# The head of a two-block transformer kernel: input and first two projections by blocks of 256 features

## The diff under test

The input comes in four DMAs of 256 features each, and behind each of them the matching quarters of the first two weight chunks (q0 and k0), with a semaphore for each block. Blocks 0, 1 and 2 are turned first, block 3 in the midst of the products. ScalarE and VectorE work by blocks: two tiles of the input, two quarter chunks, two tiles of squares. q0 and k0 run side by side, two feature tiles of one and then of the other. The sums for the norm go into v0 (`token_major`), and the second chunk after them (q1) is split before the inverse of the RMS. The small vectors are fetched by the sync engine behind the input; the rotation tables and the mask wait for the last block of the input. The TensorE makes 6 + 10 + 10 products of 128 columns whose result nobody reads in its first waits, and ScalarE loads its table for Copy early.

```diff
@@ make_plan
-        pl.unit(("xt", k), "d")
+        pl.aside(("xt", k), "d", 2 + k % 2)
@@ block.sync
-            for r in range(NT):
-                sp.dma_start(XIN[:, r, :], a["x"][0].rearrange("(i r) d -> r i d", r=NT)[r]).then_inc(x_in, 16)
+            for f in range(4):
+                feats = slice(f * CW, (f + 1) * CW)
+                sp.dma_start(XIN[:, :, feats], a["x"][0][:, feats].rearrange("(i r) d -> i r d", r=NT)
+                             ).then_inc(x_in[f], 16)
+                for c in range(2):
+                    sp.dma_start(slot(WS, c, KD, CW)[:, 2 * f:2 * f + 2, :],
+                                 chunk_source(pl.chunks[c][0])[:, 2 * f:2 * f + 2, :]).then_inc(first_in[f], 16)
+            (the DMAs of the small vectors but the first, which ScalarE issued before)
...
-            c = 0
+            c = 2
@@ block.gpsimd
+            pool.wait_ge(x_in[3], 16)
             pool.dma_start(TAB, a["rotation"]).then_inc(tabs_in, 16)
@@ TensorE
-            def token_major(key):
+            def token_major(key, norm=None):
...
                 for k in range(KD):
+                    if norm and k == 2:
+                        norm_sum(norm, KD)
+                    if norm and k == 4:
+                        norm_spread(norm)
...
-            pe.wait_ge(x_in, 16 * NT)
-            for j in range(4):
-                key = ("xt", j)
-                take_pair(key)
+            def idle_products(n):
+                for _ in range(n):
+                    nc.tensor.matmul(bank(3)[:, 0:P], IDN[:, :], ONES[:, :], start=True, stop=True, skip_group_check=True)
+            def input_turned(f):
+                key = ("xt", f)
+                pe.wait_ge(x_in[f], 16)
+                if f == 1:
+                    pe.wait_ge(small_dve, 1)
+                if f >= 2:
+                    pe.wait_ge(dve_out, pl.dve_out["xt", f - 2])
                 for m in range(2):
                     for r in range(NT):
                         last = nc.tensor.transpose(pair(key)[:, m, r * P:(r + 1) * P],
-                                                   XIN[:, r, (2 * j + m) * P:(2 * j + m + 1) * P], IDN[:, :])
+                                                   XIN[:, r, (2 * f + m) * P:(2 * f + m + 1) * P], IDN[:, :])
                 last.then_inc(acc_ready, 1)
+            def first_step(c, k):
+                key = pl.chunks[c][0]
+                pe.wait_ge(lo_done, pl.lo[("x", 0), k])
+                if k < 6:
+                    pe.wait_ge(first_lo, k // 2 * 2 + c + 1)
+                else:
+                    weights(c)
+                for m in range(2):
+                    part = slice(m * P, (m + 1) * P)
+                    last = three(pair(key)[:, m, :], slot(WH, c, KD, CW)[:, k, part], slot(WL, c, KD, CW)[:, k, part],
+                                 UH[:, k, :], UL[:, k, :], k == 0, k == KD - 1)
+                if k == KD - 1:
+                    last.then_inc(acc_ready, 1)
+            def vectors_turned():
+                (two transposes of the small vectors, and the product of the bias table)
+            idle_products(6)
+            input_turned(0)
+            input_turned(1)
+            idle_products(10)
+            input_turned(2)
+            idle_products(10)
+            for k, turn in ((0, None), (2, 3), (4, None), (6, None)):
+                if k == 6:
+                    vectors_turned()
+                for c in range(2):
+                    first_step(c, k)
+                    first_step(c, k + 1)
+                    if c == 0 and turn:
+                        input_turned(turn)
@@ ScalarE, layer 0
+            table(ACT.Copy)
-                    for k in range(KD):
-                        hi_of_gained(("x", L), k, (dve_out, pl.dve_out["xt", k // 2]))
-                        if k == 3:
-                            hi_of_chunk(0)
-                    hi_of_chunk(1)
+                    for f in range(4):
+                        for k in (2 * f, 2 * f + 1):
+                            hi_of_gained(("x", L), k, (dve_out, pl.dve_out["xt", f]))
+                        act.wait_ge(first_in[f], 32)
+                        for c in range(2):
+                            nc.scalar.activation(first_part(WH, c, f), first_part(WS, c, f), ACT.Copy
+                                                 ).then_inc(first_hi if f < 3 else w_hi, 1)
+                        squares(("x", L), lambda k: X[:, k, :], (2 * f, 2 * f + 1))
...
                 hi_of_chunk(c0 + 2)
+                if L == 0:
+                    hi_of_chunk(c0 + 3)
                 rms(("x", L), D)
@@ VectorE, layer 0
+                    for f in range(4):
+                        key = ("xt", f)
+                        ready(key)
+                        nc.vector.tensor_copy(X[:, 2 * f:2 * f + 2, :], pair(key)).then_inc(dve_out, 1)
+                        for k in (2 * f, 2 * f + 1):
+                            lo_of_gained(("x", L), k)
+                        for c in range(2):
+                            if f < 3:
+                                dve.wait_ge(first_hi, 2 * f + c + 1)
+                            else:
+                                dve.wait_ge(w_hi, c + 1)
+                            tt(first_part(WL, c, f), first_part(WS, c, f), first_part(WH, c, f).bitcast(F32),
+                               ALU.subtract).then_inc(first_lo if f < 3 else w_split, 1)
+                        add_squares(("x", L), 2 * f, 2 * f + 2)
                     vectors()
                     bias_rows()
...
+                if L == 0:
+                    lo_of_chunk(c0 + 2)
+                    lo_of_chunk(c0 + 3)
                 inverse(("x", L))
...
-                        if hh == 1 or i > 0:
+                        if hh == 1 or i > (L == 0):
                             lo_of_chunk(pl.chunk[key] + 2)
```

More of the change, by code:

```diff
@@ L499, in pair @@
             return bank(2 * pl.pair[key], 2).rearrange("p (a b) -> p a b", a=2)
-        x_in = sem("x_in")
+        x_in = [sem(f"x_in{f}") for f in range(4)]
+        first_in = [sem(f"first_in{f}") for f in range(4)]
+        first_hi = sem("first_hi")
+        first_lo = sem("first_lo")
         identity_in = sem("identity_in")
@@ L618, in chunk_source, with landing, first_part @@
             }[kind](*key[1:])
+        def landing(c):
+            return 16 * (c // 2)
+        def first_part(t, c, f):
+            return slot(t, c, KD, CW)[:, 2 * f:2 * f + 2, :]
         def slot(t, c, kt, n):
@@ L776, in _ @@
         def _(sp):
-            for r in range(NT):
-                sp.dma_start(XIN[:, r, :], a["x"][0].rearrange("(i r) d -> r i d", r=NT)[r]).then_inc(x_in, 16)
+            for f in range(4):
[5 more added lines that the diff above has]
+                                 chunk_source(pl.chunks[c][0])[:, 2 * f:2 * f + 2, :]).then_inc(first_in[f], 16)
+            at_row = VECTORS[0][1]
+            n_dma = 0
+            for name, n in VECTORS[1:]:
+                src = a[name]
+                src = src.rearrange("(k p) -> k p", p=P) if len(src.shape) == 1 else (
+                    src.rearrange("l (k p) -> (l k) p", p=P) if len(src.shape) == 2
+                    else src.rearrange("l t (k p) -> (l t k) p", p=P))
+                done = 0
+                while done < n:
+                    r = at_row % P
+                    m = min(n - done, P - r)
+                    sp.dma_start(ROWS[r:r + m, at_row // P, :], src[done:done + m, :]).then_inc(consts_in, 16)
+                    n_dma += 1
+                    done += m
+                    at_row += m
+            assert n_dma == vector_dmas
             def load(c, src):
                 key, kt, n, _ = pl.chunks[c]
-                if c >= 2:
-                    sp.wait_ge(w_split, c - 1)
+                sp.wait_ge(w_split, c - 1)
                 sp.dma_start(slot(WS, c, kt, n), src).then_inc(landed[c % 2], 16)
@@ L1098, in _ @@
             pe.wait_ge(gains_in, 16)
-            nc.tensor.transpose(bank(5)[:, 0:FIRST], ROWS[0:FIRST, 0, :], IDN[0:FIRST, 0:FIRST]).then_inc(small_pe, 1)
-            pe.wait_ge(x_in, 16 * NT)
-            for j in range(4):
-                key = ("xt", j)
-                take_pair(key)
+            pe.wait_ge(const_ok, 2)
+            nc.tensor.transpose(bank(7)[:, 0:FIRST], ROWS[0:FIRST, 0, :], IDN[0:FIRST, 0:FIRST]).then_inc(small_pe, 1)
+            def idle_products(n):
[8 more added lines that the diff above has]
+                    pe.wait_ge(dve_out, pl.dve_out["xt", f - 2])
                 for m in range(2):
@@ L1106, in _ @@
                         last = nc.tensor.transpose(pair(key)[:, m, r * P:(r + 1) * P],
-                                                   XIN[:, r, (2 * j + m) * P:(2 * j + m + 1) * P], IDN[:, :])
+                                                   XIN[:, r, (2 * f + m) * P:(2 * f + m + 1) * P], IDN[:, :])
                 last.then_inc(acc_ready, 1)
+            def first_step(c, k):
```

(59 more changed lines are left out.)

## The computation

```python
def first_block(x, norm_g, w_in, ...):
    for layer in range(DEPTH):                       # DEPTH = 2
        h = rms_norm(x, norm_g[layer])               # x: [1, 512, 1024]
        p = h @ w_in[layer]                          # 1024 -> 5824 columns
        c_q, c_kv, k_r, gate_a, dil_qkv, gate_b = jnp.split(p, split_points, axis=-1)
        a = mla_attention(c_q, c_kv, k_r, ...) * jax.nn.silu(gate_a)
        b = dilated_attention(dil_qkv, cos_d, sin_d) * jax.nn.silu(gate_b)
        x = x + jnp.concatenate([a, b], axis=-1) @ w_out[layer]
    return rms_norm(x, final_g)
```

## Where the time went without the edit

| | before |
|---|---|
| time, median of 3 runs | 2206.28 us (2205.87 to 2206.8) |
| the profiled execution's own time | 2205.55 us |
| its span | 2203.8 us |
| mean granted TensorE clock | 0.988 of full speed |
| TensorE busy with products | 2126.2 us (96%) |
| VectorE busy | 1171.2 us (53%) |
| ScalarE busy | 776.3 us (35%) |
| chain that ended last | PE 88%, DVE 7%, ACT 3%, issue 2%, DMA 1% |

### Profiler output for the unedited kernel

The page is one execution under the profiler, slowest core; times in us unless marked ns, Lnnn a source line. Parts: engine busy times, 40 slices in busy tenths (PEclk is TensorE's granted clock), DMA queues, the critical chain, the costliest instruction groups (busy, mean ns, idle before and its releaser), DMA issues.

```text
span 2203.8 us, 28271 instructions
## 1 busy us (share of the span) xinstructions
PE 2126.2 (96%) x11693; PEld 1756.1 (80%) x11693; DVE 1171.2 (53%) x1589; ACT 776.3 (35%) x1229; POOL 39.9 (2%) x75
## 2 busy tenths in 40 slices
PE   6999999999999999999999998999999989999997
PEld 5888878678888887688888886787788867888886
DVE  4655556656555557654444446685643446333334
ACT  3252334533242525543222224354633233222223
POOL 0101000000101000000000001000000000000000
PEclk9999999999999999999999999999999999999998
DMA  4423212112313222113232224233032221333221
GB/s 151 120 66 96 77 58 79 39 50 84 116 40 115 68 77 69 40 58 95 95 95 95 96 97 143 77 115 115 21 96 96 96 95 61 104 96 101 95 96 39
DMA packets 157280, 188.49 MB, mean 86 GB/s; under 512 B 4018, under 2 KB 147700, under 8 KB 157044
## 3 DMA queue, kind: packets, MB, share of 16 engines
q1 hardware_dynamic: 152256, 174.34, 25.0%
q0 software_dynamic: 4464, 12.47, 1.8%
q10 hardware_dynamic: 452, 0.15, 0.0%
HBM read 181.68 MB, written 7.36 MB: 86 GB/s over the span
## 4 chain that ended last, share of the span: by engine, by line
PE 88%; DVE 7%; ACT 3%; issue 2%; DMA 1%; SPq 0%; DVEq 0%; ACTq 0%
PE PS L881 26%; PE PS L883 26%; PE PS L882 26%; PE PS L967 4%; PE PS L1008 2%; PE PS L979 2%; PE PS L1093 1%; DVE WL L1745 1%; DVE TMP L1997 1%; ACT PR L1379 1%; DMA ARENA<-in_x 1%; ACT PR L1376 0%; DVE PS L1853 0%; DVE X L2009 0%; PE PS L931 0%
## 5 line engine op out<-in xcount | busy, mean ns | idle before, releaser
L881 PE MATMUL PS<-UH,WH 128*128 128x512 f32 x1712 | 675.5, 395 | 20.7 <-DVE UL L1798 10.2
L883 PE MATMUL PS<-UH,WL 128*128 128x512 f32 x1712 | 669.7, 391 | 0.0
L882 PE MATMUL PS<-UL,WH 128*128 128x512 f32 x1712 | 669.7, 391 | 0.0
L1306 ACT ACTIVATE WH<-WS 128x2048 fp32r<-128x2048 f32 x103 | 197.3, 1916 | 621.9 <-PE PS L883 621.9
L881 PEld LDWEIGHTS PS<-UH,WH 128*128 128x128 f32 x1712 | 323.7, 189 | 92.9 <-issue 19.1
L883 PEld LDWEIGHTS PS<-UH,WL 128*128 128x128 f32 x1712 | 323.4, 189 | 68.6
L882 PEld LDWEIGHTS PS<-UL,WH 128*128 128x128 f32 x1712 | 323.7, 189 | 66.4 <-issue 0.7
L1745 DVE TENSOR_TENSOR WL<-WS,WH 128x2048 fp32r<-128x2048 f32 x103 | 235.8, 2289 | 229.9 <-ACT WH L1306 229.7
L2023 DVE TENSOR_TENSOR WL<-WS,WH 128x2048 fp32r<-128x2048 f32 x44 | 100.7, 2288 | 149.3 <-ACT WH L1462 149.3
L1462 ACT ACTIVATE WH<-WS 128x2048 fp32r<-128x2048 f32 x44 | 84.4, 1917 | 260.0 <-PE PS L883 260.0
L881 PE MATMUL PS<-HH,WH 128*128 128x512 f32 x352 | 136.9, 389 | 0.0
(11 more groups left out here) (279 smaller groups left out, 2674.0 us busy)
## 6 DMA issues: line engine op xcount, KB each, us to landing
WS<-in_ffn_w SPq DMA_DIRECT2D x66, 1024.0 KB, 5.2
WS<-in_w_in SPq DMA_DIRECT2D x64, 1024.0 KB, 5.4
WS<-in_w_out SPq DMA_DIRECT2D x8, 1024.0 KB, 5.1
WS<-in_w_gate SPq DMA_DIRECT2D x8, 1024.0 KB, 5.4
WS<-in_w_attn_out SPq DMA_DIRECT2D x4, 1024.0 KB, 5.1
WS<-in_w_lru_out SPq DMA_DIRECT2D x4, 1024.0 KB, 5.1
WS<-in_w_o SPq DMA_DIRECT2D x4, 1024.0 KB, 5.1
bias_skewed<-bias_rows POOLq DMA_DIRECT2D x1, 3072.0 KB, 13.8
```

The source lines that it names most:

```text
L881: nc.tensor.matmul(dst, sh, mh, start=start, stop=False, skip_group_check=True)
L882: nc.tensor.matmul(dst, sh, ml, start=False, stop=False, skip_group_check=True)
L883: return nc.tensor.matmul(dst, sl, mh, start=False, stop=stop, skip_group_check=True)
L1306: nc.scalar.activation(WH[:, c % 2, 0:kt * n], WS[:, c % 2, 0:kt * n], ACT.Copy).then_inc(w_hi, 1)
```

## A guess before measuring

TensorE was taken to bound the kernel, but not its head. v0 starting 10 to 14 us earlier, less about 1 us at k1, with nothing given back later, gave 2195 us, range 2191.5 to 2199.5.

## Timing with the edit

The kernel needs nearly the same time, 0.19% less.

| | before | after |
|---|---|---|
| median | 2206.29 us (12 runs) | 2201.95 us (12 runs, 2198.26 to 2206.84) |
| ratio, 95% interval | | 0.9981 [0.9974, 0.9989] |
| profiled execution, its span | 2205.55 us, 2203.8 us | 2201.98 us, 2200.2 us |
| mean granted clock | 0.988 | 0.987 |
| TensorE busy | 2126.2 us | 2133.3 us |

The change makes the kernel 4.3 us faster. Forecast were 11.3 us.

The account below looks back on a forecast made before the run.

Parts of the forecast that it names:

- TensorE waits for the input and the first split chunk, then runs at half clock.: Head before the change: input wait until 13.2 us, first split chunk until 26.1 us, half-clock products until about 32 us.
- The first product near 12 us, from a quarter of the input landing near 6 us and VectorE's work on it.: Head after: quarter lands near 6 us; turning 1.6 us, copy 1.2 us, two input tiles and a quarter chunk precede the product.
- VectorE 5.2 us for a block.: In q0 and k0: VectorE about 5.2 us per block, matched by TensorE's 24 products of 0.23 us, 5.5 us.
- TensorE sets the pace, k0 ends at 37 to 40 us, 1.6 us of wait, v0 at 38 to 42 us.: q0 and k0: 96 products 22 us; k0 ends near 37 us at full clock; v0 chunk, split after q0, costs the wait.
- the forecast 10 to 14 us: Gain at the head, from v0 starting at 38 to 42 us instead of 52 us.
- From v0 to q1 14.6 us as before.: v0 to q1: unchanged 14.6 us, as the RMS comes in v0 and the rotation of q0 ends with v0.
- The rotation of k0 and the softplus delay k1 by about 1 us.: Ahead of k1: these two delay the split for k1 by about 1 us, taken off the gain.
- Nothing later should give it back.: Rest of the kernel: the queues downstream all shift together, so the 10 to 14 us, less about 1 us, stays.

## Looking back

### Why the gain was 4.3 us and not 11

The main cause of the measured outcome: turning each quarter of the input as it lands lets the first product start at 16.8 us instead of 26.1 us, and v0, the third projection, at 42.8 us instead of 53.5 us. With the turns held until the whole input is there, the kernel took 2210.0 us and v0 started at 52.3 us. Of those 10.7 us, 3.6 us reached the end of the profiled execution (4.3 us in the medians): 5.0 us were lost in and beside stretches with the granted clock at half (1.3 us in v0, 1.7 us in k1, 2.0 us more than 1300 us farther on), and 2.1 us to a new wait ahead of k1, the fifth projection.

Point by point:

- *TensorE waits for the input and the first split chunk, then runs at half clock.* Right: 7.5 and 6.6 us of waits before; 1.2 us for the input after, and none for a first chunk.
- *The first product near 12 us, from a quarter of the input landing near 6 us and VectorE's work on it.* It came at 16.8 us. The landing and VectorE's path were sound: with the 26 idle products left out, the quarter had landed by 5.0 us and its chunk was split for q0 by 11.1 us. The term was mis-sized because TensorE's own queue was left out. Six idle products held the first turn until 7.7 us, and so the split until 13.5 us; and ahead of the first product stand the turns of the second and third block and twice ten idle products, the last of them and a turn behind the split. Even without any idle product the third block landed only at 13.0 us and the first product came at 14.7 us, at half clock, so that v0 moved by only 0.9 us.
- *VectorE 5.2 us for a block.* It took 5.9 us, 0.8 us of it a wait for ScalarE's rounding; without effect, as TensorE was 4 us behind it at the last block (split by 31.1 us, used at 35.3 us).
- *TensorE sets the pace, k0 ends at 37 to 40 us, 1.6 us of wait, v0 at 38 to 42 us.* Pace and wait (1.8 us) right; k0 ended at 41.0 us and v0 started at 42.8 us, both just outside. The point it was compared with was misread: the chain of waits shows the spread of the norm at 51.9 us, but the last step of k0 stands behind it, so k0 ended near 53.5, not 52 us. So a start later than forecast was in part offset by a baseline read too early, and that the gain at v0 (10.7 us) fell within the forecast 10 to 14 us is partly luck.
- *From v0 to q1 14.6 us as before.* After the change it was 14.4 us; but that stretch had taken 13.1 us before. Right only by the misreading: 1.3 us of the lead were lost here. With idle products in the wait ahead of v0 the clock did not fall and v0 to q1 took 12.9 us, so what was lost is the half clock.
- *The rotation of k0 and the softplus delay k1 by about 1 us.* The right mechanism, sized at half of what it took: 2.1 us. And its price is more than its length: behind it 3.4 us ran at half clock and cost 1.7 us. With the softplus moved behind that split, wait and stretch vanished together and the kernel took 2198.1 us.
- *Nothing later should give it back.* This is the step that failed. No queue downstream does: with the softplus moved, the profiled execution kept its lead of 9.3 us from q1 to the end. But the forecast priced the clock only for the first products, and put it at nothing behind two fresh waits of 2 us on TensorE; both were followed by half clock (3.0 us in sum), and 2.0 us more went in and beside half-clock stretches 1300 us and more away.

With the softplus late and no idle products the kernel took 2196.9 us, the best execution 2195.9 us: the forecast 2195 us was about what the head could give without the wait ahead of k1 and without the half-clock stretches, not what this change gives.

Whether the clock falls at a given wait is not a property of the wait alone. The same 1.84 us ahead of v0 were followed by half clock in three profiles (the changed kernel, the one with only the softplus late, and the one that held the turns for the whole input) and by full clock in the two without the early idle products; before the change, a wait of 1.4 us ahead of q1, near 65 us, had no stretch behind it. The Trainium skill, in "TensorE: Matmul & The Clock Gate", Part 1, calls the number of products at the low clock "run-variable", by its phase at the kernel's start; that the same wait had a stretch in some profiles and none in others agrees, and whether it is what spreads the executions of the changed kernel over 2198.3 to 2206.8 us no run here shows. The same page of the Trainium skill, in its section "HAM oscillation — how this bites in real kernels", has TensorE slowed again after each wait for data, of about 3 to 5 us in its example; here waits of 1.84 and 2.04 us were followed by half clock as well.

Left open: what decides the losses far behind the head. They come together: of the six profiles of changed kernels four have the stretch near 1545 us and lose 1.7 to 2.0 us between 1345 us and the end, and two (the softplus late alone, and no idle products alone) have no such stretch and lose nothing there. Those two are also the fastest executions of their kernels, 1.8 and 1.6 us below their medians. Whether the stretch comes more often in the changed kernel than in the one before was not tried.

### What to carry to other kernels

When a head is made shorter, list every place where the critical engine will newly wait, not only the one wait that is taken away; here VectorE work that had been free beside a projection became a 2 us wait once the order of splits changed. Count a wait on TensorE of about 2 us as up to twice its length, since the half clock behind it, where it came, cost 1.5 to 1.7 us. Count filler work by its place in the engine's own queue: it holds the clock, but it also stands ahead of the first turn and of the first real product.

### What the runs showed of the hardware

- The granted clock fell behind waits as short as 1.8 us, for about 3.4 us, in some profiles and not in others. In one profile with seven and eight idle 128-column products in the waits it stayed at full behind both; behind the wait of about 2 us ahead of k1 it had fallen in all three profiles that left it unfilled.
- A profile's PEclk reads 1.00 in the first microseconds even where products step by 0.43 us, as from 14.7 to 17.3 us in the kernel without idle products. There the step between products is the better witness:

```profile
12.00:16.00 4.00, 2.97 (x11) 2.76 (x12) 3.10 (x5) 1.98 (x4) 0.00 (x0) 1.00 1.10 345
```

- The kernel before spread from 2202.6 to 2207.7 us over the 15 executions of one set, with mean granted clocks of 0.990 to 0.986. Differences of 2 to 3 us in this kernel need many executions.
